# Order of three small steps around the attention stage of a two-layer decoder kernel

**Profiler page.** The page is one execution under the profiler, slowest core; times in us unless marked ns, Lnnn a source line. Parts: engine busy times, 40 slices in busy tenths (PEclk is TensorE's granted clock), DMA queues, the critical chain, the costliest instruction groups (busy, mean ns, idle before and its releaser), DMA issues.

```text
span 2854.7 us, 55239 instructions
## 1 busy us (share of the span) xinstructions
PE 2716.4 (95%) x22435; PEld 2536.2 (89%) x22435; DVE 1488.7 (52%) x3107; ACT 1049.5 (37%) x1895; POOL 381.0 (13%) x432
## 2 busy tenths in 40 slices
PE   6999999999988899999999999989999879999998
PEld 4999998999776799999999999989987759999997
DVE  2322237887868573222473223588878766632334
ACT  4222224555354252222252222255552733422222
POOL 3000002134035120000020000030420540200000
PEclk8999999999998999999999999999999989999999
DMA  6664433322124435445344444251212253323322
GB/s 227 209 209 133 138 104 87 127 67 60 53 79 143 125 91 182 125 128 169 103 121 139 135 130 140 78 159 42 64 53 66 66 166 115 97 84 93 102 68 67
DMA packets 450450, 324.28 MB, mean 114 GB/s; under 512 B 25113, under 2 KB 403345, under 8 KB 449498
## 3 DMA queue, kind: packets, MB, share of 16 engines
q1 hardware_dynamic: 444858, 296.60, 34.9%
q0 software_dynamic: 5408, 25.17, 2.5%
HBM read 310.48 MB, written 11.24 MB: 113 GB/s over the span
## 4 chain that ended last, share of the span: by engine, by line
PE 74%; DVE 15%; DMA 3%; ACT 3%; issue 2%; POOL 1%; SPq 0%; ACTq 0%; DVEq 0%
PE PS L1371 73%; DVE lo_over L2084 1%; DVE score L2618 1%; PE PS L1619 1%; POOL kv L3124 1%; DVE best L2617 1%; DVE W L2548 1%; DVE xT L2175 1%; DMA stage<-in_w_branch_attn 1%; DVE score L2608 1%; DMA mod_stage<-in_mod_w 1%; DVE counting L2355 1%; DVE tmpn L2173 1%; DMA stage<-in_w_in 1%; DVE E L2301 1%
## 5 line engine op out<-in xcount | busy, mean ns | idle before, releaser
L1371 PE MATMUL PS<-h_hi,w_hi 128*128 128x260 f32 (+1 forms) x4000 | 846.0, 290 | 12.6 <-ACT h_hi L938 6.3
L1371 PE MATMUL PS<-h_lo,w_hi 128*128 128x260 f32 (+1 forms) x4000 | 793.8, 283 | 0.7 <-POOL h_lo L3012 0.7
L1371 PEld LDWEIGHTS PS<-h_hi,w_hi 128*128 128x128 f32 (+1 forms) x4000 | 626.1, 189 | 59.4 <-issue 41.6
L1371 PEld LDWEIGHTS PS<-h_lo,w_hi 128*128 128x128 f32 (+1 forms) x4000 | 611.4, 189 | 1.2 <-POOL h_lo L3012 1.1
L1371 PE MATMUL PS<-h_hi,lo_apart 128*128 128x260 f32 x2816 | 576.6, 283 | 0.0
L2084 DVE TENSOR_TENSOR lo_apart<-stage,w_hi 128x1024 fp32r<-128x1024 f32 (+2 forms) x301 | 313.9, 1083 | 273.8 <-ACT w_hi L911 270.6
L1371 PEld LDWEIGHTS PS<-h_hi,lo_apart 128*128 128x128 f32 x2816 | 441.0, 188 | 0.2
L911 ACT ACTIVATE w_hi<-stage 128x1024 fp32r<-128x1024 f32 (+4 forms) x442 | 393.6, 923 | 36.2 <-DMA stage<-in_w_in 15.4
L2227 DVE TENSOR_TENSOR hidf<-sil,PS 128x520 f32<-128x520 f32 x88 | 61.3, 696 | 599.7 <-PE PS L1371 591.7
L1371 PE MATMUL PS<-hid_lo,w_hi 128*128 128x260 f32 x1408 | 283.8, 283 | 0.0
L1371 PE MATMUL PS<-hid_hi,w_hi 128*128 128x260 f32 x1408 | 283.0, 282 | 0.0
(11 more groups left out here) (442 smaller groups left out, 3674.3 us busy)
## 6 DMA issues: line engine op xcount, KB each, us to landing
stage<-in_ffn_in SPq DMA_DIRECT2D x176, 512.0 KB, 4.9
mod_stage<-in_mod_w SPq DMA_DIRECT2D x128, 512.0 KB, 6.3
stage<-in_w_in SPq DMA_DIRECT2D x72, 512.0 KB, 3.8
stage<-in_ffn_out SPq DMA_DIRECT2D x64, 384.0 KB, 3.8
stage<-in_ffn_out SPq DMA_DIRECT2D x64, 320.0 KB, 3.4
mod_open<-in_mod_w SPq DMA_DIRECT2D x16, 512.0 KB, 9.6
stage<-in_w_out SPq DMA_DIRECT2D x16, 512.0 KB, 3.6
x_hold<-xT SPq DMA_DIRECT2D x2, 2080.0 KB, 7.5
```

Source lines behind the costliest of these rows:

```text
L1371: return nc.tensor.matmul(out, lhsT, rhs, start=start, stop=stop)
```

**Timings so far.**

| | before |
|---|---|
| median of 3 runs | 2857.08 us (2848.57 to 2858.74) |
| profiled execution | 2856.4 us, span 2854.7 us |
| busy: TensorE (matmul) | 2716.4 us (95%) |
| busy: VectorE, ScalarE, GpSimd | 1488.7, 1049.5, 381.0 us |
| chain that ended last | PE 74%, DVE 15%, DMA 3%, ACT 3%, issue 2%, POOL 1% |

**Computes.**

```python
def decoder_layer(x, c, params, h0_re, h0_im, attention_fn):          # called twice, for prompt (512 tokens) and samples (8)
    ...                                                                # first SwiGLU FFN
    u, q, k, v, q_idx, k_idx, w_idx, gate_a, gate_b = jnp.split(h @ w_in, splits, axis=-1)
    y_ssm, s_re, s_im = s5_mixer(u, ...)
    y_a = (y_ssm @ glu_w) * jax.nn.sigmoid(y_ssm @ glu_v)
    attn = attention_fn(q, k, v, q_idx, k_idx, w_idx)                  # 8 heads of 64
    y_b = attn.reshape(bsz, t_len, D_ATT) @ w_branch_attn
    mixed = (jax.nn.sigmoid(gate_a) * y_a + jax.nn.sigmoid(gate_b) * y_b) @ w_out
    ...                                                                # norm, gate, second SwiGLU FFN

def sparse_attend(q, k_sel, v_sel, valid):      # keys chosen by an indexer, top 128 of the prompt, top 256 of each sample's cache
    logits = jnp.einsum('bqhd,bqkhd->bqhk', q, k_sel) * ATT_SCALE
    p = jax.nn.softmax(jnp.where(valid[:, :, None, :], logits, -jnp.inf), axis=-1)
    return jnp.einsum('bqhk,bqkhd->bqhd', p, v_sel)
```

**Change tried.** VectorE takes the remainder of a finished tile (`attended`) in the pair after the one in which it did (pairs 5, 9 and 13 in place of 4, 8 and 12), at the same place within the pair. The mask over heads (`own_head`) stands ahead of the last gating by the sigmoid. TensorE's first transposes of attention weights wait for the eviction of the samples' values and of the first two prompt banks (3 evictions) and no longer for all 5; the wait for all 5 stands ahead of the first product with the values. The DMA queue sends the samples' queries to `q_hold` ahead of five output transfers and no longer behind them.

```diff
                 glu_load(3)
+                sp.wait_ge(rows_out, 1)
+                sp.dma_start(q_hold, q_s[:]).then_inc(q_held, 16)
                 sp.wait_ge(ev_a, evicts_a['glu'])
                 out('v_prompt', vP[:], lambda v: v.rearrange("a b (t p) h d -> p (a b t) (h d)", p=P))
                 out('v_sample', v_s[0:DEC, :], lambda v: v.rearrange("a b t h d -> (a b t) (h d)"))
-                sp.wait_ge(rows_out, 1)
                 out('k_sample', k_s[:], lambda v: v.rearrange("a b t h d -> (a b t) (h d)"))
                 out('kidx_prompt', kiout[:], lambda v: v.rearrange("a b (t p) d -> p (a b t) d", p=P))
                 out('kidx_sample', w_s[:, 0:IDX], lambda v: v.rearrange("a b t d -> (a b t) d"))
-
-                sp.dma_start(q_hold, q_s[:]).then_inc(q_held, 16)
...
                     if p:
+                        if p == 1:
+                            pe.wait_ge(ev_a, evicts_a['glu'])
                         values(p - 1)
                     else:
-                        pe.wait_ge(ev_a, evicts_a['glu'])
+                        pe.wait_ge(ev_a, evicts_a['v'] + 3)
...
                     if p:
                         gated_by_sigmoid(first - 1)
-                    if p % 4 == 0 and p:
+                    if p % 4 == 1 and p > 1:
                         attended(p // 4 - 1)
                     beside(second)
                 gated_by_gate(TT * H - 2)
                 weighed_by_roots(TT - 1)
                 split(chunk('glu', 2 * KD + 1))
                 attended(TT - 1)
-                gated_by_sigmoid(TT * H - 1)
-
                 dve.wait_ge(vg_used, DEC)
                 nc.vector.tensor_tensor(own_head[:].rearrange("p (h d) -> p h d", d=HD),
                                         PS[:, 2, 1, :].rearrange("p (h d) -> p h d", d=HD),
                                         of_head[:].unsqueeze(2).to_broadcast([2 * DEC * H, H, HD]), ALU.mult).then_inc(heads_masked, 1)
+                gated_by_sigmoid(TT * H - 1)
+
                 dve.wait_ge(att_s_hi, 1)
```

**Estimate beforehand.** TensorE was taken as busy for 95% of the span, with the attention chain hopping between engines. Terms 1.0 + 1.7 + 1.9 = 4.6 us a layer, 9.2 us in two, took 2857.08 to about 2848 us, range 2841 to 2856.

**Outcome.** Run time stayed within half a per cent, down by 0.44%.

| | before | after |
|---|---|---|
| median of 6 runs | 2855.82 us (2848.57 to 2858.74) | 2842.52 us (2839.67 to 2845.44) |
| ratio, 95% interval | | 0.9956 (0.9942 to 0.9970) |
| profiled execution, span | 2856.4, 2854.7 us | 2842.89, 2841.2 us |

The change made the kernel faster by 0.44%, 12.6 us (0.0044 x 2855.82), with an interval from 8.6 to 16.6 us. The busy time of TensorE fell by 3.7 us (from 2716.4 to 2712.7 us); the other 9.8 of the 13.5 us between the two spans is waiting.

The account below looks back on a forecast made before the run.

Parts of the forecast that it names:

- First transposes: TensorE's first transposes of attention weights wait for two fewer value evictions, bringing them and the following fill forward some 1.0 us.
- Pair 8: VectorE's remainder moves a pair later, so slots and key gathers come 2.0 us sooner; 1.7 us a layer reaches the end.
- Pair 12: The maxima no longer stand behind the rounding wait and remainder on VectorE, and TensorE idled for them; 1.9 us come back.
- Pair 4: The remainder moved out of this pair has no waiting consumer behind it; counted as 0.
- Mask over heads and query store: Swapping VectorE's mask with the long-done last gating gives 0; the earlier query store feeds nothing that waited, 0.
- The way to a slower time: Gathers land no sooner; remainders delay masks and key products in pairs 5, 9, 13: 2.1 us a layer; slower, chance 0.04.

**Why the prediction was right, and which term was too small.**

The main cause: VectorE no longer stops, in the pairs where a tile has just been finished, for ScalarE's rounding (about 1.3 us idle, and 0.7 us for the remainder itself) ahead of two results on which other engines wait, the slots of the gathered rows in pair 8 and the maxima in pair 12. Moving the remainders alone took the kernel from 2855.63 to 2848.25 us, ratio 0.9971 (0.9961 to 0.9980), 8.3 of the 12.6 us. The second cause is the shorter wait ahead of the first transposes: alone, 2851.39 us, ratio 0.9986 (0.9977 to 0.9995), 4.0 us. The two add up to 12.3 us.

The forecast was 2848 us with a range of 2841 to 2856 us, no change beyond 0.5%. The time was 2842.52 us, 0.44% less than before (interval 0.30 to 0.58%): in the range, near its low end. The sum was 9.2 us where 12.6 us were measured (interval 8.6 to 16.6).

The averages below go over eight traces with two layers each: the kernel before, the change, and six kernels with a part of the change or with TensorE kept busy in its wait. ScalarE's eviction of the samples' values marks the start of the stage.

- **First transposes, said to be worth 1.0 us a layer: too small.** The two evictions that are no longer waited for are worth 1.0 us, as said. But in the trace of before the granted clock was down for part of the fill and the logits that follow the 2.2 us wait (0.67 over 5 us, 1.00 after the change), and that was left out of the sum. The lead at pair 4 was 2.0 us in the first layer and 2.5 us in the second. With the old wait kept but filled with six matmuls whose output nothing reads, the clock stayed at full and 1.1 and 1.5 us came back without any earlier transpose, which is the clock's share. The clock did not fall in each execution: from the start of the stage to the masks of pair 4 it took 17.6 us on average over ten stages with the old wait (16.9 to 18.4 us) and 15.9 us over four with the shorter one, so on average the term is worth some 1.7 us, 0.7 us of them from the clock. The time of this part alone, 4.0 us (1.4 to 6.6), doesn't by itself rule out the 2.0 us foreseen for two layers. The Trainium skill, "TensorE: Matmul & The Clock Gate", section "HAM oscillation — how this bites in real kernels", tells of waits between bursts of matmuls (some 3 to 5 us for a DMA in its example) that let the clock fall, so that the next burst starts slow. The traces agree that a wait can cost the clock, but here one of 2.2 us was enough, and the burst behind it started at full clock and fell after 0.3 to 1.5 us (1.00 over 826.35 to 827.65 us, 0.50 over 827.70 to 831.00 us). The same page of the Trainium skill, section "What's actually happening", says that the number of slow matmuls at the start of a kernel varies from run to run. In these traces the fall behind the wait varied too: with the wait unchanged the clock fell in 6 of 10 stages.
- **Pair 8, said to be worth 1.7 us a layer: right up to pair 12.** With the remainder moved, the slots came 2.0 us earlier against the masks of pair 8 in each of six stages. From the masks of pair 8 to those of pair 12 it took 32.8 us on average over these six (32.2 to 33.3 us) and 34.6 us over the ten others (34.4 to 34.9 us): 1.8 us. The rest went into waits for gathered rows (the third key product still idled 2.11 us for them). That it reaches the end is not shown for this term by itself: with only this remainder moved, 1.2 and 0.4 us were left where the stage ends.
- **Pair 12, said to be worth 1.9 us: slightly small.** From its masks to its maxima 2.2 and 2.5 us were won; TensorE's wait for the maxima fell from 2.6 to 0.6 us. That is more in the second layer because the wait for the rounding was 1.78 us there, against 1.29 us in the first. Over all traces the stretch took 16.2 us in the four stages with this remainder moved and 18.6 us on average in the twelve others, a gain of 2.4 us.
- **Pair 4, said to be worth nothing: right.** With only its remainder moved, the 1.2 us of idle time ahead of it went and came back at the next weight split, which waits for ScalarE (1.84 us before, 3.42 us then); from the masks of pair 4 to those of pair 8 the stage was 0.1 us shorter in the first layer and 0.5 us longer in the second. Over all traces it took 28.6 us on average with this remainder moved and 28.2 us with it left in place, so if anything it cost a little.
- **Mask over heads and query store, said to be worth nothing: not refuted.** Alone 2854.72 us, ratio 0.9993 (0.9983 to 1.0003). The mask waits for TensorE with VectorE idle for 7.18 us after the change, 5.64 us before, so there was room for the 0.42 us gating on either side of it.
- **The way to a slower time, gathers that do not land sooner and remainders that now delay full pairs: did not happen.** With only the remainder of pair 8 moved, the third key product stood 2.1 and 2.2 us earlier. The remainders do cost something in the later pair: that of the first tile ran for 1.52 us in pair 5, against 1.25 us in pair 4.

By the traces of before and after, the lead at the maxima was 6.1 and 5.3 us, 11.4 us against 9.2 us foreseen; at the end of the stage 9.6 us were left. With the averages above in place of the trace of before it is about 11 us at the maxima. Two things that the sum left out pull against each other: the clock's fall behind the first transposes adds to the gain, and the wait for the gathered values at the end of the stage takes some of it back. That the 9.6 us lie so near the 9.2 us foreseen is luck. How much of the difference to 12.6 us is spread between executions, and how much belongs to the change, stays open: the same unchanged start of the program took from 1.9 us less to 5.9 us more than before in the seven other traces.

**What to carry to other kernels.**

A short operation that waits for another engine costs its wait plus its own time to everything behind it in its engine's queue, so look for what stands behind it and who waits for that: moving it behind a result that another engine needs paid about 2 us each time here, and moving it where the next operation waits for the same slow engine paid nothing. When TensorE waits ahead of a dense stretch, add to the price of the wait what the stretch loses at the lower clock: read the granted clock behind the wait in the trace of before.

**What the runs showed of the hardware.**

Behind a wait of TensorE as short as 2.2 us the granted clock fell to its lower level in 6 of 10 stages, and never with 1.2 us or less of idle time there (0 of 6). In those six the work behind the wait began at full clock, and the fall came 0.3 to 1.5 us into it. The same VectorE operation on 128x512 took 0.69 us in most places, but 1.25 us in pair 4 and 1.52 us in pair 5; what stretched it was not tried.
